# First FFN: normalisation factor applied to the up tiles by GpSimd instead of to the input

## The diff under test

The input of the up projection is now h times the gain, without the RMS factor; ScalarE and VectorE split each of its tiles inside the gated unit's loop. GpSimd adds the eight tiles of squares, so that TensorE sums over the partitions with one matmul, for the first and the second norm, and these stand later in TensorE's order. GpSimd multiplies each pair of up tiles (2 x 212 columns for each partition) by the factor between VectorE's addition and ScalarE's tap.

```diff
@@ ScalarE
             def square(k):
                 eng.wait_ge(glu_done, k + 1)
+                run(xu[:, k, 0, :], h[:, k, UP0:HT], ACT.Copy, scale=gain(G_FFN0)[:, k:k + 1]).then_inc(xu_hi, 1)
                 run(sq[:, k, UP0:HT], h[:, k, UP0:HT], ACT.Square).then_inc(sq0_done, 1)
...
+            split(S_UP + NSPL - 1)
+            square(KD - 1)
             chain.link(run(rinv[:, 0:1], eps[:, :], ACT.Sqrt))
-            square(KD - 1)
             eng.wait_ge(stat0_full, 1)
             run(rinv[:, :], stat_ps(NU), ACT.Sqrt, scale=1.0 / D, bias=eps[:, :]).then_inc(stat0_read, 1)
-            split(S_UP + NSPL - 1)
-            for k in range(KD):
-                eng.wait_ge(xn_done, k + 1)
-                run(xu[:, k, 0, :], xn[k % NXN], ACT.Copy).then_inc(xu_hi, 1)
...
             def tap(m, q):
-                eng.wait_ge(up_sum, m + 1)
+                eng.wait_ge(up_scaled, m + 1)
@@ TensorE
-            def statistics(done, start, n, full):
-                for k in range(KD):
-                    pe.wait_ge(done, k + 1)
-                    ins = mm(stat_ps(n), ones[:, :], sq[:, k, start:HT], start=k == 0, stop=k == KD - 1)
-                ins.then_inc(full, 1)
-            AHEAD = 3
-            statistics(sq0_done, UP0, NU, stat0_full)
-            by_tile = tuple((k, k + 1) for k in range(KD))
-            for i, k in [(i, k) for k in range(PB) for i in range(AHEAD)] + \
-                    [(i, k) for i in range(AHEAD) for k in range(PB, KD)]:
-                slab(S_UP + i, A_UP + i, NU, xu, ready_of(xu_hi, xu_lo) if i == 0 else None, by_tile, k, at=k,
-                     held=k < KD - 1)
+            def statistics(summed, start, n, full):
+                pe.wait_ge(summed, KD - 1)
+                mm(stat_ps(n), ones[:, :], sq[:, 0, start:HT], start=True, stop=True).then_inc(full, 1)
+            AHEAD = 2
+            but_last = ((0, KD - 1), (KD - 1, KD))
+            for i in range(AHEAD):
+                slab(S_UP + i, A_UP + i, NU, xu, ready_of(xu_hi, xu_lo) if i == 0 else None, but_last, 0, held=True)
+            for i in range(AHEAD):
+                slab(S_UP + i, A_UP + i, NU, xu, ready_of(xu_hi, xu_lo) if i == 0 else None, but_last, 1, at=KD - 1)
+            statistics(sq0_sum, UP0, NU, stat0_full)
...
             slab(S_KV, A_K, ND, xkv, ready_of(xkv_hi, xkv_lo))
+            slab(S_KV + 1, A_K + 1, ND, xkv)
             pe.wait_ge(stat0_read, 1)
-            statistics(sq1_done, DN0, ND, stat1_full)
-            slab(S_KV + 1, A_K + 1, ND, xkv)
+            statistics(sq1_sum, DN0, ND, stat1_full)
@@ VectorE
+                if m >= 1:
+                    x_low(m - 1, G_FFN0, xu, xu_hi, xu_lo, UP0, NU)
                 gated(m)
-            dve.wait_ge(stat0_read, 1)
-            nc.vector.reciprocal(rinv[:, :], rinv[:, :]).then_inc(rinv0, 1)
-            dve.wait_ge(rinv0, 1)
...
-            normal(0)
-            for k in range(KD):
-                if k + 1 < KD:
-                    normal(k + 1)
-                normal_low(k)
+            x_low(KD - 1, G_FFN0, xu, xu_hi, xu_lo, UP0, NU)
             ahead(S_UP + NSPL - 1)
...
                 up_whole(m)
+                if m == 0:
+                    dve.wait_ge(stat0_read, 1)
+                    nc.vector.reciprocal(rinv[:, :], rinv[:, :]).then_inc(rinv0, 1)
                 ahead(S_UP + 2 * m + 1 + NSPL)
                 conv(m)
@@ GpSimd
+            def squares_sum(done, start, sem):
+                for k in range(1, KD):
+                    pool.wait_ge(done, k + 1)
+                    if k >= 2:
+                        pool.wait_ge(sem, k - 1)
+                    tt(sq[:, 0, start:HT], sq[:, 0, start:HT], sq[:, k, start:HT], ALU.add).then_inc(sem, 1)
+
+            squares_sum(sq0_done, UP0, sq0_sum)
+            pool.wait_ge(rinv0, 1)
+            for m in range(KF):
+                pool.wait_ge(up_sum, m + 1)
+                tt(whole_up[m % 2], whole_up[m % 2], rinv[:, None, :].to_broadcast([P, 2, NU]), ALU.mult
+                   ).then_inc(up_scaled, 1)
+            squares_sum(sq1_done, DN0, sq1_sum)
```

More of the change, by code:

```diff
@@ L262, in trunk @@
     abuf = [z.put(f"abuf{n}", ND) for n in range(NAB)]
-    xn = [t[:, 0:NU] for t in (*vsum, *gsum)]
-    NXN = len(xn)
     z = Zone(Z_XU, Z_ACT - Z_XU)
@@ L340, in trunk @@
         low_out, gate_sum, value_sum, dn_half = sem("low_out"), sem("gate_sum"), sem("value_sum"), sem("dn_half")
-        glu_sig, glu_mul, glu_done, sq0_done, xn_done, xu_hi, xu_lo, stat0_full, stat0_read, rinv0 = (
-            sem(n) for n in ("glu_sig", "glu_mul", "glu_done", "sq0_done", "xn_done", "xu_hi", "xu_lo", "stat0_full",
-                             "stat0_read", "rinv0"))
+        glu_sig, glu_done, sq0_done, sq0_sum, xu_hi, xu_lo, stat0_full, stat0_read, rinv0, up_scaled = (
+            sem(n) for n in ("glu_sig", "glu_done", "sq0_done", "sq0_sum", "xu_hi", "xu_lo", "stat0_full",
+                             "stat0_read", "rinv0", "up_scaled"))
         tap_done, tap1_added, conv_done, silu_done, act_done, act_hi, act_lo = (
             sem(n) for n in ("tap_done", "tap1_added", "conv_done", "silu_done", "act_done", "act_hi", "act_lo"))
+        sq1_sum = sem("sq1_sum")
         sq1_done, xkv_hi, xkv_lo, xq_done, stat1_full, stat1_read, rinv1, kt_done, col_full, col_read, \
@@ L1479, in gated @@
                 dve.wait_ge(value_sum, m + 1)
-                tt(vsum[m % 2][:, :], vsum[m % 2][:, :], gsum[m % 2][:, :], ALU.mult).then_inc(glu_mul, 1)
-                dve.wait_ge(glu_mul, m + 1)
+                link(tt(vsum[m % 2][:, :], vsum[m % 2][:, :], gsum[m % 2][:, :], ALU.mult))
                 pr = vsum[m % 2][:, :].rearrange("p (t c) -> p t c", t=T)
```

## What the kernel has to compute

```python
def rms_norm(x, gain):
    y = x * lax.rsqrt(jnp.mean(x * x, axis=-1, keepdims=True) + RMS_EPS)
    return y * gain

def conv_ffn(h, w_up, conv_w, w_down):
    up = h @ w_up                       # D_MODEL 1024 -> 2 * 2816
    up = causal_depthwise_conv(up, conv_w)   # 3 taps along the sequence
    gate, val = jnp.split(up, 2, axis=-1)
    return (jax.nn.silu(gate) * val) @ w_down

h = h + s5_mixer(rms_norm(h, s5_norm), ...)   # ends in val * sigmoid(gate), both from w_glu
h = h + conv_ffn(rms_norm(h, ffn_norm[0]), ffn_w_up[0], ffn_conv[0], ffn_w_down[0])
```

## Where the time went without the edit

| what | value |
| --- | --- |
| time, median of 2 runs | 471.08 us (470.22 to 471.95) |
| the profiled execution's own time | 469.0 us |
| span of its slowest core | 467.2 us |
| busy in the span: PE, DVE, ACT, POOL | 415.8, 319.1, 244.5, 23.6 us |
| first up matmul, first down matmul, start | 154.16 us, 264.3 us |
| mean granted TensorE clock, 150 to 155, 155 to 160, 160 to 165 us | 0.83, 0.50, 0.99 |
| reciprocal of the first norm (L1504) | 1.48 us |
| one tap on ScalarE (L738) | 0.47 us |

### Its profile

The page is one execution under the profiler, slowest core; times in us unless marked ns, Lnnn a source line. Parts: engine busy times, 40 slices in busy tenths (PEclk is TensorE's granted clock), DMA queues, the critical chain, the costliest instruction groups (busy, mean ns, idle before and its releaser), DMA issues.

```text
span 467.2 us, 10478 instructions; the slowest of 8 cores (460.9 to 467.2 us)
## 1 busy us (share of the span) xinstructions
PE 415.8 (89%) x4209; PEld 328.5 (70%) x4209; DVE 319.1 (68%) x699; ACT 244.5 (52%) x480; POOL 23.6 (5%) x25
## 2 busy tenths in 40 slices
PE   0825787999998899999999999999988989999995
PEld 0614776779997799999999999999464434444531
DVE  6997898678786699999999967665057213333421
ACT  2496222268666388788878756554036124333320
POOL 2002253200000000000000000000000000000000
PEclk9965999999999799999999999999995999999998
DMA  8910475448976169899999898867929999999200
GB/s 218 323 51 1 86 120 90 90 74 270 330 245 192 46 208 286 263 271 277 278 278 274 222 272 252 221 235 257 290 76 323 321 343 297 325 337 337 100 0 24
DMA packets 30684, 99.32 MB, mean 213 GB/s; under 512 B 3563, under 2 KB 13101, under 8 KB 25261
## 3 DMA queue, kind: packets, MB, share of 16 engines
q1 hardware_dynamic: 29117, 96.07, 69.0%
q10 hardware_dynamic: 1520, 2.58, 1.8%
HBM read 97.40 MB, written 1.25 MB: 211 GB/s over the span
## 4 chain that ended last, share of the span: by engine, by line
PE 85%; DVE 6%; ACT 5%; issue 2%; DMA 1%; ACTq 0%
PE ps L992 30%; PE ps L993 14%; PE ps L1060 12%; PE ps L1068 6%; PE ps L1256 4%; PE ps L903 4%; PE ps L890 3%; PE ps L945 2%; PE ps L917 1%; ACT win L623 1%; PE ps L939 1%; PE ps L1075 1%; PE ps L1031 1%; PE ps L1145 1%; PE ps L1157 1%
## 5 line engine op out<-in xcount | busy, mean ns | idle before, releaser
L1464 DVE TENSOR_TENSOR w_lo<-raw,w_hi 128x1024 fp32r<-128x1024 f32 (+1 forms) x88 | 104.8, 1195 | 25.2 <-ACT w_hi L666 24.9
L992 PE MATMUL ps<-xu,w_hi 128*128 128x424 f32 x352 | 110.2, 377 | 3.4 <-DVE xu L1513 3.4
L666 ACT ACTIVATE w_hi<-raw 128x1024 fp32r<-128x1024 f32 (+1 forms) x88 | 90.8, 1036 | 28.2 <-PE ps L993 28.0
L993 PE MATMUL ps<-xu,w_lo 128*128 128x212 f32 x352 | 92.7, 263 | 0.0
L992 PEld LDWEIGHTS ps<-xu,w_hi 128*128 128x128 f32 x352 | 67.9, 193 | 5.6 <-issue 3.7
L993 PEld LDWEIGHTS ps<-xu,w_lo 128*128 128x128 f32 x352 | 68.8, 195 | 0.0
L992 PE MATMUL ps<-act,w_hi 128*128 128x420 f32 x176 | 53.2, 368 | 0.0
L993 PE MATMUL ps<-act,w_lo 128*128 128x210 f32 x176 | 45.5, 259 | 0.0
L992 PE MATMUL ps<-xg,w_hi 128*128 128x432 f32 x128 | 39.7, 373 | 0.0
L993 PEld LDWEIGHTS ps<-act,w_lo 128*128 128x128 f32 x176 | 33.6, 191 | 0.0
L992 PEld LDWEIGHTS ps<-act,w_hi 128*128 128x128 f32 x176 | 33.0, 188 | 0.5
(11 more groups left out here) (314 smaller groups left out, 690.2 us busy)
## 6 DMA issues: line engine op xcount, KB each, us to landing
raw<-w_up SPq DMA_DIRECT2D x44, 512.0 KB, 5.5
raw<-w_glu SPq DMA_DIRECT2D x16, 512.0 KB, 9.0
raw<-w_dn SPq DMA_DIRECT2D x16, 448.0 KB, 5.4
big_act<-w_up SPq DMA_DIRECT2D x7, 1024.0 KB, 10.8
big<-w_up SPq DMA_DIRECT2D x6, 1024.0 KB, 18.8
big_raw<-w_up SPq DMA_DIRECT2D x5, 1024.0 KB, 12.6
big<-w_dn SPq DMA_DIRECT2D x5, 1024.0 KB, 14.4
toep<-kern_scratch SPq DMA_DIRECT2D x64, 64.0 KB, 3.4
```

The source lines that it names most:

```text
L666: run(w_hi[:, s % NSPL, 0:n], raw_of(s), ACT.Copy).then_inc(hi_done, 1)
L992: mm(acc_of(a, 2 * n), hi, x[:, k, :, :].rearrange("p e n -> p (e n)"), start=start, stop=False)
L993: return mm(acc_of(a, n), lo, x[:, k, 0, 0:n], start=False, stop=stop)
L1464: tt(w_lo[:, s % NSPL, n], raw_of(s)[:, n], f32(w_hi[:, s % NSPL, n]), ALU.subtract).then_inc(lo_done, 1)
```

## Measured

The edit cost 4.8% of the run time.

The changed kernel takes 493.43 us (median of 11 runs, 491.51 to 497.63) against 471.11 us before (median of 10). The ratio is 1.0484, with a 95% interval of 1.0456 to 1.0513: slower by 4.8%. In some executions cores ran at a lower granted clock and the time is longer; the ratio leaves these out.

A forecast was written before the change was run, and what follows sets the result against it. TensorE was taken to bound the first FFN, then be held to VectorE's lengthened loop. The sum was 24.5 - 9 - 2.3 = about +13 us, from 471 to 484 us, range 475 to 497.

The forecast's parts named there:

- The gap ahead of the up matmuls: First FFN, before its up matmuls: TensorE's idle time removed by an earlier start, plus clock, less the last tile: 9 us gained.
- summing the second norm's squares with one matmul instead of eight: Before the second K slab: one sum matmul replaces eight, saving about 2.3 us.
- The limit of the stage: First FFN: VectorE's loop grows from 4.74 to about 5.95 us and holds TensorE, about 1.05 us on each of 22 tiles.
- multiply of 848 elements: GpSimd's multiply ahead of ScalarE's tap, priced by elements at about 1.75 us; additions wait about 1.2 us more.
- more is possible: Later recovery: little expected; one GpSimd operation beside a busy VectorE took 2.5 us, so a larger loss was left open.
- The products were put at 23 us: First FFN: TensorE held to VectorE's longer loop, about 1.05 us on each of 22 tiles, 23 us lost.
- The case against: First FFN: multiply nearer 1 us, or four prepared slabs absorbing its latency; only the removed gap shows, about 461 us.
- The 1.48 us reciprocal in the loop: VectorE's loop in the first FFN: the square-root's reciprocal enters once, adding 1.48 us, for a loss of 24.5 us.

## Review

### Why the prediction was right on the direction, and wrong in a size and a wait

The main cause of the slowdown, from 471.1 to 493.4 us: GpSimd's product stands in VectorE's in-order loop, between VectorE's addition of an up tile and the taps (the convolution's terms for it), and takes 2.01 us, about half of it because it waits for VectorE's weight subtraction, which began 0.16 us ahead. VectorE's loop over a tile grew from 4.74 to 6.34 us, and in the same loop VectorE also prepares TensorE's weights. With the products left out the kernel took 457.9 us, so they cost 35.5 us; the rest of the change gives 13 us back.

- **The gap ahead of the up matmuls.** The prediction gave about 9 us for the earlier start and the clock, and 2.3 us for summing the second norm's squares with one matmul instead of eight: 11.3 us. Without the products the kernel was 12.9 us faster than before, and from the first K matmul to the first query matmul, where the second norm stands, the trace shows 2.4 us. These terms held, a little low.
- **The limit of the stage.** The prediction said that VectorE needs 4.74 us for a tile, almost TensorE's pace of 4.9, and that every added wait there slows TensorE. That was right. With the products left out the loop was 4.75 us and TensorE never idle in mid-stage; with them, VectorE's 22 additions took 134.2 us from the first to the last instead of 100.9, and this is the 33.3 us by which the two projections grew.
- **The size of the operand was wrong.** The prediction priced a "multiply of 848 elements" at 1.75 us. It is 424: a partition holds 2 x 212. With VectorE idle, the product took 1.10 us in all 22 tiles. Its rule, time by the number of elements, did not hold either: GpSimd's products of 512 elements took 1.06 us in the kernel before, less than this one of 424.
- **A wait was missed.** The prediction had nothing on VectorE and GpSimd holding each other up, save that one GpSimd operation of 2.5 us meant "more is possible". They take turns: with the subtraction in front the product took 2.01 us, and with the subtraction held back behind it 1.10 us, and the kernel fell by 8 us, to 485.2 us. With the product made but used by nobody, a tap addition of VectorE grew from 0.43 to 1.28 us, and the kernel took 475.5 us against 457.9 without the product. That operation of 2.5 us was this wait, in the trace of before: it stood behind a VectorE product of 1.75 us with both inputs in SBUF, while GpSimd took its usual time in the five places where the same VectorE product had an input in PSUM. "Beside a busy VectorE" was the wrong reading of it. The Trainium skill states this on its page "SBUF — State Buffer", in the sections "SBUF: two separate sides" and "Who interferes with whom": VectorE's second read interface is GpSimd's only one, an operation of VectorE with two SBUF inputs takes it, and whichever starts first has it for the whole instruction. By that rule, the traces agree, in both orders: the product took 1.09 us and the subtraction behind it 1.91, or the subtraction took 1.21 us and the product behind it 2.01.
- **That the forecast came near was partly luck.** A product priced 0.65 us too long (1.75 for 1.10) stood in for a wait of 0.91 us that was left out (1.10 to 2.01), so the loop was put at 5.95 us and measured at 6.34. The products were put at 23 us and cost 35.5; all else was put at a gain of 9.8 us (11.3 less 1.5 for a reciprocal) and gave 12.9. The two misses have opposite signs, and leave the 9.4 us between the forecast 484 us and the measured 493.4 us. The measured time is inside the range (475 to 497 us), but the step that carries it there was incomplete.
- **What the right size alone would have given.** Without that wait, addition 0.59, hand-over 0.07, product 1.10, hand-over 0.04 and tap with its hand-over 0.51 us put the first tap addition 2.31 us after the addition began, instead of 1.64: a loop of about 5.41 us. This is an estimate from rows of these traces; it is close to the 5.39 us of the kernel with the product on VectorE, which took 471.6 us. A forecast with only the size mended would so have said "no change", and missed. By the same estimate some 14 of the 35.5 us come from the product's place in the in-order loop and some 22 us from the two engines taking turns; no run separates the two.
- **The case against** was that a product of about 1 us, or four prepared slabs of weights, would leave only the gain, and 461 us. By itself the product does take 1.10 us. But the wait adds 0.9 us to it, and even without the wait the loop of the estimate above, 5.41 us, is longer than TensorE's 4.9. Nor do prepared slabs help against a delay that comes back with every tile: in the changed kernel TensorE waited 21 times, 25.1 us in all, besides the stalls that have a releaser.
- **The 1.48 us reciprocal in the loop** was counted as a loss. In the kernel without products it stands in the loop as well, and TensorE waited there only 0.5 us in all, for an input tile: by itself it cost TensorE nothing.

On which engine makes this product faster, the Trainium skill, page "GPSIMD Engine Reference", section "Engine selection", puts two-input element-wise work on VectorE and calls GpSimd about two times slower. The traces agree: 0.60 us against 1.10 us.

### What to carry to other kernels

Before work moves from VectorE to GpSimd, look at what VectorE runs at that moment: where it reads two inputs from SBUF, the two engines take turns, and an idle GpSimd is no free engine. Ask then in whose in-order queue the result is needed; here the same product cost 13.7 us on VectorE, the limiting engine, and 35.5 us on the nearly idle one. Read the free size of an operand from its row (128x424) before it is priced. And where one operation of a group takes more than twice its median, as the 2.5 us among GpSimd's 1.06 us here, look up what ran beside it: it can be the price of the very overlap that is planned.

### What the runs showed of the hardware

- A wait of VectorE or GpSimd for the other is recorded as busy time of the waiting instruction: 2.01 us for 1.10 us of product, 1.28 us for 0.43 us of tap addition, 1.91 us for 1.21 us of subtraction. No idle time and no releaser points to it; only the spread of one group's durations does.
- It depends on where VectorE's inputs lie: beside a VectorE product of 1.75 us with one input in PSUM, three GpSimd products took 3.10 us, and beside the same product with both inputs in SBUF 4.54 us.
- A wait added to the engine that limits the stage made the kernel 8 us faster, since it let the shorter operation go first and the tap run under the longer one.
- After 3.42 us of idle time late in the stage the granted clock was 0.50 (1.2 GHz), and TensorE's pairs of matmuls came every 0.57 us instead of 0.30 us until about 300.7 us: a short stall can cost more than its own length.
